# A two-layer transformer trunk on eight cores: ring of raw weight buffers from four to six (later eight), small loads two places later

**Profiler page.** The page is one execution under the profiler, slowest core; times in us unless marked ns, Lnnn a source line. Parts: engine busy times, 40 slices in busy tenths (PEclk is TensorE's granted clock), DMA queues, the critical chain, the costliest instruction groups (busy, mean ns, idle before and its releaser), DMA issues.

```text
span 463.2 us, 5426 instructions; the slowest of 8 cores (459.4 to 463.2 us)
## 1 busy us (share of the span) xinstructions
PE 443.3 (96%) x2095; PEld 353.2 (76%) x2095; DVE 342.7 (74%) x358; ACT 283.1 (61%) x336; POOL 32.4 (7%) x54
## 2 busy tenths in 40 slices
PE   7999899999999999999999999989889999999994
PEld 5888686776887787888888888877657788877783
DVE  4882889986446878766767554478897998878875
ACT  5873954543327868556564634368577987676662
POOL 4003020000002420000000000131001100000000
PEclk9999999999999999999999999989999999999999
DMA  7999568874452399866557566422798699999981
GB/s 206 340 294 353 195 191 297 254 249 161 175 183 91 101 292 320 291 222 234 220 185 249 212 252 203 172 91 91 223 320 292 231 320 330 326 329 347 343 298 47
DMA packets 17084, 110.35 MB, mean 238 GB/s; under 512 B 2579, under 2 KB 2579, under 8 KB 4510
## 3 DMA queue, kind: packets, MB, share of 16 engines
q1 hardware_dynamic: 17042, 109.97, 70.8%
q10 hardware_dynamic: 16, 0.03, 0.0%
HBM read 109.47 MB, written 0.52 MB: 237 GB/s over the span
## 4 chain that ended last, share of the span: by engine, by line
PE 60%; DMA 14%; DVE 14%; ACT 8%; issue 2%; POOL 1%; SPq 0%; DVEq 0%; POOLq 0%; ACTq 0%
PE ps L547 33%; PE ps L554 19%; DMA raw<-weights 9%; DVE WL L1205 9%; ACT WH L941 4%; DMA b_low<-b_below 3%; DMA h_own<-x_own 1%; PE ps L692 1%; PE ps L678 1%; PE ps L693 1%; PE ps L691 1%; PE ps L680 1%; PE ps L656 1%; ACT XS L993 1%; DVE XS L1238 1%
## 5 line engine op out<-in xcount | busy, mean ns | idle before, releaser
L1205 DVE TENSOR_TENSOR WL<-raw,WH 128x2048 fp32r<-128x2048 f32 x96 | 219.0, 2287 | 70.8 <-ACT WH L941 70.2
L941 ACT ACTIVATE WH<-raw 128x2048 fp32r<-128x2048 f32 x98 | 187.1, 1915 | 76.8 <-PE ps L547 49.7
L547 PE MATMUL ps<-WH,XS 128*128 128x512 f32 (+1 forms) x496 | 123.7, 390 | 1.0 <-DVE XS L1238 0.8
L547 PEld LDWEIGHTS ps<-WH,XS 128*128 128x128 f32 x496 | 91.5, 188 | 20.9 <-DVE XS L1238 1.9
L547 PE MATMUL ps<-WL,XS 128*128 128x512 f32 (+1 forms) x248 | 65.7, 386 | 0.0
L547 PE MATMUL ps<-WH,HS 128*128 128x512 f32 x240 | 59.6, 390 | 0.0
L547 PEld LDWEIGHTS ps<-WL,XS 128*128 128x128 f32 x248 | 46.2, 188 | 9.5
L547 PEld LDWEIGHTS ps<-WH,HS 128*128 128x128 f32 x240 | 44.9, 188 | 9.3
L554 PE MATMUL ps<-WH,XS 128*128 128x512 f32 (+1 forms) x160 | 44.7, 403 | 2.8 <-DVE v_halo L1305 1.5
L554 PE MATMUL ps<-WL,XS 128*128 128x512 f32 (+1 forms) x160 | 43.1, 393 | 0.2
L554 PEld LDWEIGHTS ps<-WH,XS 128*128 128x128 f32 x160 | 29.2, 195 | 10.3 <-DVE XS L1234 2.0
(11 more groups left out here) (178 smaller groups left out, 412.0 us busy)
## 6 DMA issues: line engine op xcount, KB each, us to landing
raw<-weights SPq DMA_DIRECT2D x98, 1024.0 KB, 7.4
ln<-ln_gb SPq DMA_DIRECT2D x4, 512.0 KB, 13.3
g_post<-gains SPq DMA_DIRECT2D x4, 512.0 KB, 9.4
raw<-weights SPq DMA_DIRECT2D x2, 512.0 KB, 7.9
h_own<-x_own SPq DMA_DIRECT2D x1, 512.0 KB, 5.2
y<-xn_own SPq DMA_DIRECT2D x2, 256.0 KB, 2.1
h_halo<-x_halo SPq DMA_DIRECT2D x1, 256.0 KB, 5.8
ws_st<-ws_own SPq DMA_DIRECT2D x1, 256.0 KB, 19.2
```

The costliest lines, as they stand in the source:

```text
L547: mm = nc.tensor.matmul(dst, own_part(x, k, part), w[u % NW][:, slot * width:(slot + 1) * width], start=k == first, stop=k == last)
L941: nc.scalar.activation(WH[i % NW][:, :], raw[r][:, :], ACT.Copy).then_inc(w_hi, 1)
L1205: nc.vector.tensor_tensor(WL[i % NW][:, :], raw[RAW[i][0]][:, :], f(WH[i % NW][:, :]), ALU.subtract).then_inc(w_lo, 1)
```

**Starting point.**

| quantity | before |
|---|---|
| time, median of 3 runs | 473.11 us (464.32, 473.11, 475.61) |
| profiled execution, span of its slowest core | 463.2 us (cores 459.4 to 463.2 us) |
| TensorE / VectorE / ScalarE / GpSimd busy | 443.3 / 342.7 / 283.1 / 32.4 us |
| share of the chain that ended last: PE / DMA / DVE / ACT | 60% / 14% / 14% / 8% |
| raw weight load, issue to landing, median | 7.4 us |
| HBM read | 109.47 MB, 237 GB/s over the span |

**Computes.**

```python
# x: 1024 x 1024, float32. Layer 0: gated MLP mixer, layer 1: windowed attention; each with a SwiGLU FFN
def layer0(h):
    z = gelu(rms_norm(h, g0) @ w_in + b_in)        # 1024 -> 4096, the bias is b_in
    u, v = split(z)
    v = layer_norm(v, ln_g, ln_b)
    mixed = einsum('gij,bnjgd->bnigd', masked(w_s), v) + b_s
    h = h + rms_norm((u * mixed) @ w_out, g_post0)
    return h + rms_norm(swiglu(rms_norm(h, g1)), g_post1)
def layer1(h):                                     # K and V shared, window of 128, sinks
    q = rope(rms_norm(h, g3) @ w_q)
    h = h + rms_norm(softmax_with_sinks(q, k_band) @ v_band @ w_o, g_post2)
    return h + rms_norm(swiglu(rms_norm(h, g4)), g_post3)
# swiglu: 1024 -> 2 x 2816 -> 1024
```

**Change tried.** The ring NR goes from four raw buffers to six (eight from unit 63 on). The 16 KB per partition come from the scratch space for GpSimd's own transfers, which this kernel never issues: it is set to 1024 bytes. The one-time buffers take units 6 to 8. The points in the load order at which small loads are issued are written in terms of NR and lie two units later, but for the third post-norm gain (at U_G1) and the fourth (at U_G1 + 10), which stay.

```diff
-NR = 4
+NR = 6
 NW = 4
+
+DMA_SCRATCH = 1024
@@ the loop over units on SyncE
-                if i == 9:
+                if i == NR + 5:
                     sp.wait_ge(b_ready, N_V)
                     load_bias(sp, 1)
-                if i == 7:
+                if i == NR + NR_FIRST:
                     load_spatial()
                     sp.dma_start(gain_t[:, :, :], gains_t).then_inc(gain_t_loaded, 16)
-                if i == 8:
+                if i == NR + 4:
                     sp.wait_ge(g_spread, 2)
                     load_ln(0)
                     load_ln(1)
-                if i == 13:
+                if i == NR + 9:
                     load_attention()
-                if i in (15, 18):
-                    load_ln(i // 3 - 3)
-                if i == 22:
+                if i in (NR + 11, NR + 14):
+                    load_ln((i - NR - 11) // 3 + 2)
+                if i == NR + 18:
                     sp.wait_ge(v_normed, N_V)
                     gain(g_post, 5, g_post_loaded)
-                if i == U_G0 + 10:
+                if i == U_G0 + NR + 6:
                     sp.wait_ge(y_gain, Y_BEFORE[2, "h"])
                     gain(g_post, 6, g_post_loaded)
@@
-    nc = bacc.Bacc("TRN2", target_bir_lowering=False, num_devices=CORES)
+    nc = bacc.Bacc("TRN2", target_bir_lowering=False, num_devices=CORES, dynamic_dma_scratch_size=DMA_SCRATCH)
```

**Predicted.** The prediction took TensorE, busy in 96% of the span, to bound most of the kernel; +6 us at the start and -3.5 us near the end gave about 467 us, set at 469 us as a median, between 462 and 478 us.

**Outcome.** Run time went up by 1.1%.

| quantity | before | after |
|---|---|---|
| comparable times | 464.13, 464.32 us | 468.86, 469.22, 469.80 us |
| median of all runs | 468.72 us (4 runs) | 469.51 us (4 runs) |
| ratio to before, 95% interval | | 1.011 (1.0087 to 1.0133) |
| profiled execution, cores | 459.4 to 463.2 us | 463.6 to 467.1 us |
| TensorE busy, slowest core | 443.3 us | 445.0 us |

The changed kernel is slower by 1.1%, some 5 us.

A forecast was written before the change was run, and what follows sets the result against it.

The forecast's parts named there:

- main cause: At the start, the second bias load lands near 50 us behind two more units (6.2 to 6.9 us); TensorE loses about 6 us.
- sum: Whole kernel: +6 - 3.5 = +2.5 us on an execution of 463 to 464 us, so about 467 us.
- The path to it: At the start, the bias is issued near 27.7 us as before, then waits behind 2 x 1.05 MB more in the queue.
- the gain at the end: Second feed-forward layer: two more units fetched in 300 to 350 us, later ones land up to 6.2 us earlier; gain 3 to 4 us.
- The last step, from the sum to the time: Whole kernel: from about 467 us to 469 us, as one median of times like those of before, 464 to 476 us.
- The clearly slower way: Late start drags queued ScalarE and VectorE work; TensorE loses 9 us or more, end gains nothing: 479 us; slower by over 2%: 0.11.

**Why the prediction was right in its main cause and wrong in its sum.**

**The main cause was foreseen, with its size.** It said that the second bias load would stand behind two more units of 1 MB in the one transfer queue, land some 6 us later and cost TensorE about 6 us. The bias landed at 49.2 us instead of 43.2 us and the later work stood 6.1 us later, means of eight cores. With the bias load alone put back two places, and the larger ring kept, the kernel took 460.86 us, 0.994 of the kernel before on the same chip; as changed it is 1.011. With the bias moved in the kernel before, and nothing else, the cores that kept full clock took 5.2 us more than before on the same chip (5.9 us for two of them, by the traces). The place of the bias in the load order is the whole loss.

**The path to it was told wrongly in one point.** The bias was said to leave near 27.7 us as before and to lie longer in the queue. It left at 33.74 us on the slowest core and took 15.57 us to land, as long as before (15.88 us); on the mean of eight cores it left 4.8 us later (33.5 us for 28.7 us) and took 1.2 us longer. The two units and the layer-norm pairs ahead of it were held at the issue: SyncE spent 7.97 us on the two layer-norm issues and 2.64 us on the next unit's. With the bias alone moved in the kernel before, the path was the predicted one: it left at 29.0 us and took 20.0 us, and landed at 49.0 us. The landing comes out the same either way, since it is the bytes ahead that count. The Trainium skill, "DMA: Bandwidth & Descriptors", section "Queues, rings and completion order", says that each transfer engine consumes its descriptors in ring order; the trace agrees: with 2.1 MB more ahead the bias lands 6.0 us later, at 336 GB/s 6.2 us.

**The term that failed is the gain at the end.** It was put at 3 to 4 us: the transfers would run two units ahead and TensorE would regain what it had lost. The mechanism is right: ScalarE's wait for raw weights late in the kernel fell from 18.9 us on the slowest core to nothing, and with the late ring cut back to six it was 15 to 17 us again. The place was not: the extra units were to be fetched in 300 to 350 us, where the transfers' share in fact fell from 0.56 to 0.38 as units 61 and 62 had gone out before 300 us; it rose in 350 to 400 us, from 0.89 to 1.00. What spoiled the sum is the size. The gain was worked out from the slowest core, which had lost more than the others. From the bias matmul of the fifth slab (the first of u, whose bias came late) to the last 24 us of the chain it took 374.3 us (with 1.5 us for a dip of the clock in it), on the other seven cores 370.7 to 372.1 us, and 370.0 us is what TensorE needs. On the mean of eight cores the span behind that matmul fell from 402.1 to 401.1 us; the dip struck four cores instead of one, which is 3 x 1.5/8 = 0.6 us, so the buffers gave 1.6 us. With the two late buffers alone taken away the same reckoning gives 1.7 us. So the sum was +6 - 3.5 = +2.5 us and should have been +6.1 - 1.6, and 0.6 us for the dip: 5.1 us. By the comparable times, 469.2 us against 464.2 us, it is 5.0 us. Whether the dip on more cores belongs to the change is not shown.

**The last step, from the sum to the time, failed too and hid the direction.** The sum said slower, about 467 us on an execution of 463 to 464 us (these and 2.5 us make 466 us); the time was then set at 469 us as a median of mixed times. That it came out so (469.51 us) is luck: the comparable times are 469.2 us where the sum had 467 us, and the 2 us added for mixed times made up for the gain that was put too high. And 469 us stands below the 473.11 us that was given for before, and so reads as a gain of 0.9% where the sum said a loss of 0.5% and a loss of 1.1% was measured. With the gain at its measured size the same step would have given 471 us, still below. A time must be given against the base that it will be compared with.

**The clearly slower way did not come.** It had TensorE lose 9 us or more because the work of ScalarE and VectorE queued behind the bias would be dragged along. It was dragged along, but by the same 6 us: from the landing of the bias to its matmul in the fifth slab took 15.3 us before and 15.4 us after. Nor did the clock, which fell to 1.2 GHz behind the stall, add much: with TensorE kept busy through the stall it stayed at 2.4 GHz and that matmul came only 0.3 us sooner after the bias.

**What to carry to other kernels.**

When a ring of buffers gets deeper, every small load written in terms of the ring moves behind more bytes of the same queue: work out for each when it lands (bytes ahead over the rate) and who stands behind it, and put the one that an in-order engine waits for ahead of the deepened prefetch (here 0.994 of before in the best order and 1.011 as written, with the same buffers). Take a gain from all cores: what the slowest core lost in one execution is more than the buffers can give back.

**What the runs showed that was not expected.**

- An issue on SyncE takes long where much is outstanding. The two layer-norm issues took 7.97 us in the changed kernel and 1.60 us with the bias alone put back, where SyncE had issued nothing between 7.4 and 27.8 us (the transfers, still 0.99 busy, were working off the nine units). What exactly holds an issue is not shown. Here are the issues of the changed kernel's slowest core:

```profile
14.20 3.68 SPq L423 DMA_DIRECT2D bs_h<-bs_halo  x1
...
18.67 2.62 SPq L415 DMA_DIRECT2D raw<-weights  x1
21.33 7.97 SPq L399 DMA_DIRECT2D ln<-ln_gb  x2
29.34 2.64 SPq L415 DMA_DIRECT2D raw<-weights  x1
32.03 1.67 SPq L385 DMA_DIRECT2D b_full<-b_twice  x2
33.74 0.33 SPq L386 DMA_DIRECT2D b_low<-b_below  x1
```

- The place in the order fixes when a load lands, not how it gets there. Two places later the bias landed at 49.2 us with the ring of six and at 49.0 us with the ring of four, but it took 15.8 us from issue to landing in the one and 20.0 us in the other, as in the first the issue itself was held. With the bias alone put back it took 9.2 us and landed by 37.7 us. All are means of eight cores.
- A half clock over a dozen matmuls, 426 ns each, cost 0.3 us on the mean and not the 2 to 3 us of their own times, because another chain of engines set the pace there: with TensorE kept busy and its clock up, it waited 1.5 us for VectorE on two of four cores.
